# Output projection and FFN: four places for split weight strips in place of two

### What is the reference?

```python
def _swiglu(h, w1, w3, w2):
    return (jax.nn.silu(h @ w1) * (h @ w3)) @ w2
...
    h = x
    for i in range(DEPTH):
        a = _rmsnorm(h, mix_norm_g[i])
        j = i // N_MIXERS
        if i % N_MIXERS == 0:
            mix = _nsa_mixer(a, nsa_w_in[j], nsa_gate_b[j], nsa_cmp_pe[j], nsa_cmp_w1[j],
                             nsa_cmp_w2[j], nsa_w_out[j], slopes)
        else:
            mix = _stick_breaking_mixer(a, sb_w_in[j], sb_w_out[j])
        h = h + mix
        h = h + _swiglu(_rmsnorm(h, ffn_norm_g[i]), ffn_w1[i], ffn_w3[i], ffn_w2[i])
    return _rmsnorm(h, final_norm_g)
```

### What was edited?

The strips get four places. `WeightSlots` puts places 2 and 3 in the columns 0 to 511 of tiles that this stage uses only from column 720 on; there each strip lies as two rows of 2 KB in each partition, and all four places are addressed in that form. The semaphores of the loads are four; strips 2 and 3 are loaded at once, later ones when the low part of strip s - 4 is made. ScalarE and VectorE split strips 2 and 3 before they handle the first result, and then at each step the strip 3 further on in place of 1. On TensorE the first two strips of the FFN ran together, tile by tile; now these two and the third take seven tiles each, then come the two matmuls of the norm's sum, then the last tile of all three.

```diff
@@ -2827,6 +2827,36 @@
 MIDDLE_BANKS = (0, 1, 2, 3, 5, 6)
 
 
+SLOTS = 4
+
+
+class WeightSlots:
+
+    def __init__(self, m, tag):
+
+        t = SEQ * 4
+
+        def spare(name, base, pair, dt=F32):
+            return m.at(f"{name}{tag}", base, [P, KT, SEQ], dt)[:, 2 * pair:2 * pair + 2, 0:HALF]
+
+        def usual(tile):
+            return [tile[:, i].rearrange("p (a k) n -> p a (k n)", a=2) for i in range(2)]
+
+        room, low = m.big + KT * t, m.xr + KT * t
+        self.all32 = usual(m.W32) + [spare("w322", room, 0), spare("w323", room, 1)]
+        self.high = usual(m.WHI) + [spare("whi2", room, 2, F32R), spare("whi3", room, 3, F32R)]
+        self.low = usual(m.WLO) + [spare("wlo2", low, 0, F32R), spare("wlo3", low, 1, F32R)]
+
+    def strip(self, part, s, n):
+
+        return part[s % SLOTS][:, :, 0:n * P // 2]
+
+    def tile(self, part, s, n, k):
+
+        a, b = divmod(k, n // 2)
+        return part[s % SLOTS][:, a, b * P:(b + 1) * P]
+
+
 def recent_middle(nc, m, tag, span, w_out, w1, w3, w2, next_norm, loaded, retired, loads_too=None):
 
     t, n, cols = SEQ * 4, span.cols, span.all
@@ -2840,6 +2870,7 @@
     def spare(i):
         return room[:, i // 2, (i % 2) * n:(i % 2) * n + n]
 
+    w = WeightSlots(m, tag)
     sq, total, rstd, log = spare(0), spare(1), spare(2), spare(3)
     total_hi, total_lo = room_r[:, 2, 0:n], room_r[:, 2, n:2 * n]
     one, sil, prod, scaled_out = [[spare(a + i) for i in range(2)] for a in (6, 8, 10, 12)]
@@ -2880,8 +2911,9 @@
         @block.sync
         def _(sp):
             for s in range(2, N):
-                sp.wait_ge(low, s - 1)
-                sp.dma_start(m.W32[:, s % 2, 0:depth(s), :], source(s)).then_inc(loaded[s % 2], 16)
+                if s >= SLOTS:
+                    sp.wait_ge(low, s - SLOTS + 1)
+                sp.dma_start(w.strip(w.all32, s, depth(s)), source(s).rearrange("p (a k) n -> p a (k n)", a=2)).then_inc(loaded[s % SLOTS], 16)
                 kind, c, i = STRIPS[s]
                 if loads_too and kind == "up" and c == 1:
                     loads_too(sp, in_chunk(i))
@@ -2891,11 +2923,11 @@
             def split_high(s):
                 if s >= N:
                     return
-                act.wait_ge(loaded[s % 2], 16 * (s // 2 + 1))
-                if s >= 2:
-
-                    act.wait_ge(multiplied, s - 1)
-                nc.scalar.copy(m.WHI[:, s % 2, 0:depth(s), :], m.W32[:, s % 2, 0:depth(s), :]).then_inc(high, 1)
+                act.wait_ge(loaded[s % SLOTS], 16 * (s // SLOTS + 1))
+                if s >= SLOTS:
+
+                    act.wait_ge(multiplied, s - SLOTS + 1)
+                nc.scalar.copy(w.strip(w.high, s, depth(s)), w.strip(w.all32, s, depth(s))).then_inc(high, 1)
 
             def output_high(k):
                 nc.scalar.copy(o_hi[:, k, cols], m.proj[:, k, cols]).then_inc(oh, 1)
@@ -2933,8 +2965,10 @@
             split_high(1)
             for k in range(4, KT):
                 output_high(k)
+            split_high(2)
+            split_high(3)
             for s in range(1, N + 1):
-                split_high(s + 1)
+                split_high(s + SLOTS - 1)
                 kind, c, i = STRIPS[s - 1]
                 if kind == "out":
                     x_high(i)
@@ -2966,8 +3000,8 @@
                 if s >= N:
                     return
                 dve.wait_ge(high, s + 1)
-                nc.vector.tensor_tensor(m.WLO[:, s % 2, 0:depth(s), :], m.W32[:, s % 2, 0:depth(s), :],
-                                        m.WHI[:, s % 2, 0:depth(s), :].bitcast(F32), ALU.subtract).then_inc(low, 1)
+                nc.vector.tensor_tensor(w.strip(w.low, s, depth(s)), w.strip(w.all32, s, depth(s)),
+                                        w.strip(w.high, s, depth(s)).bitcast(F32), ALU.subtract).then_inc(low, 1)
 
             def output_low(k):
                 dve.wait_ge(oh, k + 1)
@@ -3017,9 +3051,11 @@
             split_low(1)
             for k in range(4, KT):
                 output_low(k)
+            split_low(2)
+            split_low(3)
             for s in range(1, N + 1):
                 drain(s - 1)
-                split_low(s + 1)
+                split_low(s + SLOTS - 1)
                 kind, c, i = STRIPS[s - 1]
                 if kind == "out":
                     x_low(i)
@@ -3040,9 +3076,9 @@
                     pe.wait_ge(drained, s - 5)
 
             def tile_products(s, k, hi, lo):
-                whi, wlo = m.WHI[:, s % 2, k, :], m.WLO[:, s % 2, k, :]
-                for n_, (w, x) in enumerate(((whi, hi), (whi, lo), (wlo, hi))):
-                    last = nc.tensor.matmul(bank(s), w, x[:, k, cols], start=(k == 0 and n_ == 0),
+                whi, wlo = w.tile(w.high, s, depth(s), k), w.tile(w.low, s, depth(s), k)
+                for n_, (part, x) in enumerate(((whi, hi), (whi, lo), (wlo, hi))):
+                    last = nc.tensor.matmul(bank(s), part, x[:, k, cols], start=(k == 0 and n_ == 0),
                                             stop=(k == depth(s) - 1 and n_ == 2))
                 return last
 
@@ -3054,19 +3090,19 @@
                         pe.wait_ge(ol, k + 1)
                     last = tile_products(s, k, o_hi, o_lo)
                 last.then_inc(multiplied, 1)
-            for k in range(KT):
+            early = [(s, k) for k in range(KT - 1) for s in (KT, KT + 1)] + [(KT + 2, k) for k in range(KT - 1)]
+            for s, k in early:
+                if not k:
+                    ready(s)
                 pe.wait_ge(xl, k + 1)
-                for s in (KT, KT + 1):
-                    if not k:
-                        ready(s)
-                    last = tile_products(s, k, m.XH, m.XL)
-                    if k == KT - 1:
-                        last.then_inc(multiplied, 1)
-                if k == KT - 3:
-                    pe.wait_ge(total_split, 2)
-                    nc.tensor.matmul(m.PS[:, 7, 0:n], m.ones[:], total_hi, start=True, stop=False)
-                    nc.tensor.matmul(m.PS[:, 7, 0:n], m.ones[:], total_lo, start=False, stop=True).then_inc(rooted, 1)
-            for s in range(KT + 2, N):
+                tile_products(s, k, m.XH, m.XL)
+            pe.wait_ge(total_split, 2)
+            nc.tensor.matmul(m.PS[:, 7, 0:n], m.ones[:], total_hi, start=True, stop=False)
+            nc.tensor.matmul(m.PS[:, 7, 0:n], m.ones[:], total_lo, start=False, stop=True).then_inc(rooted, 1)
+            pe.wait_ge(xl, KT)
+            for s in range(KT, KT + 3):
+                tile_products(s, KT - 1, m.XH, m.XL).then_inc(multiplied, 1)
+            for s in range(KT + 3, N):
                 kind, c, i = STRIPS[s]
                 ready(s)
                 down = kind == "down"
@@ recent_layers
-    w_loaded = sems(nc, tag, "wloaded0", "wloaded1")
+    w_loaded = sems(nc, tag, *[f"wloaded{i}" for i in range(SLOTS)])
+    kept = len(TAKEN)
...
-    retired = TAKEN[10:]
-    del TAKEN[10:]
+    retired = TAKEN[kept:]
+    del TAKEN[kept:]
```

### Where does the old version spend its time?

How to read it: one execution, slowest core, us unless ns; L and a number is a source line. 1 busy time by engine, 2 the same in 40 slices (tenths; PEclk the granted TensorE clock), 3 DMA queues, 4 the chain that set the end, 5 groups by cost and what they waited for, 6 DMA issues and landing times. The chain is left out here.

```text
span 956.5 us, 14830 instructions; the slowest of 8 cores (951.2 to 956.5 us)
## 1 busy us (share of the span) xinstructions
PE 874.4 (91%) x5575; PEld 799.8 (84%) x5575; DVE 635.7 (66%) x990; ACT 542.1 (57%) x903; POOL 210.0 (22%) x264
## 2 busy tenths in 40 slices
PE   4999999977999999997979999999977899899995
PEld 3788898976989888996979999999966799667774
DVE  5753542555878878785745565565658589688885
ACT  7441621356898989985444334433456565377674
POOL 4500000017585867641600000000000011100000
PEclk9999999996999999998989999999997899999998
DMA  8122341230000000001435566754432466179993
GB/s 262 33 69 64 114 121 45 88 112 16 1 12 1 13 1 2 1 2 45 135 108 154 157 195 220 233 159 160 141 98 71 143 211 207 59 224 308 321 317 129
DMA packets 43856, 113.62 MB, mean 119 GB/s; under 512 B 5488, under 2 KB 5792, under 8 KB 43776
## 3 DMA queue, kind: packets, MB, share of 16 engines
q1 hardware_dynamic: 42704, 110.54, 37.1%
q0 software_dynamic: 1072, 2.05, 1.0%
HBM read 112.05 MB, written 0.52 MB: 118 GB/s over the span
## 5 line engine op out<-in xcount | busy, mean ns | idle before, releaser
L2898 ACT CAST WHI<-W 128x1024 fp32r<-128x1024 f32 (+1 forms) x76 | 78.0, 1026 | 142.6 <-PE PS L3045 101.1
L147 PE MATMUL PS<-XH,WHI 128*128 128x512 f32 (+3 forms) x392 | 123.9, 356 | 24.8 <-DVE WLO L334 16.0
L147 PE MATMUL PS<-XL,WHI 128*128 128x512 f32 (+3 forms) x392 | 120.6, 348 | 0.0
L147 PE MATMUL PS<-XH,WLO 128*128 128x512 f32 (+3 forms) x392 | 120.4, 347 | 0.0
L2969 DVE TENSOR_TENSOR WLO<-W,WHI 128x1024 fp32r<-128x1024 f32 (+1 forms) x76 | 91.5, 1204 | 42.1 <-ACT WHI L2898 41.5
L329 ACT CAST WHI<-W 128x1024 fp32r<-128x1024 f32 (+1 forms) x45 | 46.6, 1037 | 119.3 <-PE PS L147 105.2
L3045 PE MATMUL PS<-XH,WHI 128*128 128x304 f32 x352 | 107.4, 305 | 5.9 <-DVE WLO L2969 5.9
L3045 PE MATMUL PS<-XH,WLO 128*128 128x304 f32 x352 | 107.5, 306 | 0.0
L3045 PE MATMUL PS<-XL,WHI 128*128 128x304 f32 x352 | 106.6, 303 | 0.0
L2636 DVE TENSOR_TENSOR rppr<-PS,rppr 128x384 fp32r<-128x384 f32 (+2 forms) x160 | 84.5, 559 | 27.6 <-ACT rppr L2421 27.3
L147 PEld LDWEIGHTS PS<-XH,WHI 128*128 128x128 f32 (+1 forms) x392 | 73.8, 194 | 34.4 <-issue 12.5
(11 more groups left out here) (380 smaller groups left out, 2185.3 us busy)
## 6 DMA issues: line engine op xcount, KB each, us to landing
lstridedr<-tail_w SPq DMA_DIRECT2D x69, 512.0 KB, 11.6
W<-w SPq DMA_DIRECT2D x60, 512.0 KB, 3.7
W<-nsa_in SPq DMA_DIRECT2D x20, 512.0 KB, 3.7
W<-sb_in SPq DMA_DIRECT2D x16, 512.0 KB, 4.7
H<-x SPq DMA_DIRECT2D x8, 512.0 KB, 11.7
W<-cmp_strips SPq DMA_DIRECT2D x8, 512.0 KB, 4.4
W<-nsa_out SPq DMA_DIRECT2D x8, 512.0 KB, 3.7
lstridedr<-sb_queries SPq DMA_DIRECT2D x8, 512.0 KB, 5.5
```

Of the source, the lines that this page charges most:

```text
L147: last = nc.tensor.matmul(out[:, span.psum(part)], w[:, k, :], x[:, k, part], start=(k == 0 and w is whi and x is xh), stop=(k == n - 1 an ...
L2898: nc.scalar.copy(m.WHI[:, s % 2, 0:depth(s), :], m.W32[:, s % 2, 0:depth(s), :]).then_inc(high, 1)
```

### How long did it take before?

| | before |
|---|---|
| median of 3 runs | 959.46 us (958.54 to 974.23) |
| the profiled execution | 958.04 us, span 956.5 us on core 7 |
| spans of the 8 cores | 951.2 to 956.5 us |
| busy share of the span | TensorE 91%, VectorE 66%, ScalarE 57%, GpSimd 22% |
| matmuls of this stage (L3045) | 447.8 to 709 us of the span |
| chain of waits, the line `PE PS L4294` of a later stage | 8% |

### What happened to the run time?

Faster: a run takes 1.2% less time than it did.

| | before | after |
|---|---|---|
| median | 959.0 us (4 runs) | 948.29 us (4 runs) |
| ratio, 95% interval | 1 | 0.9881 (0.9846 to 0.9917) |
| profiled span, slowest core | 956.5 us | 946.5 us |
| spans of the 8 cores | 951.2 to 956.5 us | 944.1 to 946.5 us |

The kernel became 1.2% faster: 10.7 us between the medians, with an interval of about 8 to 15 us. The forecast was 8.1 us.

What follows compares the result with a forecast made beforehand. The prediction took TensorE as the bound in the output projection and FFN. Of 8.8 us lost at the turn, 0.7 us would remain, so 959.5 - 8.1 = 951.4 us, with a range from 948 to 956 us.

Steps and rivals of the forecast that it cites:

- the turn: From output projection to FFN, 477 to 497 us: 82 matmuls need 11.2 us, so 8.8 us are lost and 8.1 us saved.
- the 0.7 us that the prediction kept back: Loss expected to remain at the turn after the change, including a gap of about 0.3 us before strip 12.
- The half clock: Lower TensorE clock behind each of two waits at the turn: most of the loss beyond 5.3 us, forecast to go.
- The steady part: Dense TensorE stretch from 497 us on, 0.137 us per matmul: four places were said to help nothing there.
- the three strips of seven tiles: Strips 8, 9 and 10 at the turn: 63 matmuls, 8.6 us, keeping TensorE busy from about 477.2 to 485.8 us.
- The strongest way to the other side: Slower VectorE and transfers, extra splits ahead of drains in the last chunk, saving eaten: 965 us; slower by over 2%, chance 0.02.
- the starting point: Time of the whole kernel before the change, taken as 959.5 us, from which the saving of 8.1 us was subtracted.

### Why was the prediction right about the turn and low on the whole?

**The main cause.** The kernel became 10.7 us faster (959.0 to 948.29 us, ratio 0.9881, interval 0.9846 to 0.9917) because the low parts of the strips that TensorE wants at the turn from the output projection to the FFN are made ahead. Before, TensorE stood idle twice, 2.4 and 2.9 us, and on the slowest core, core 7, ran at half clock behind both: 82 matmuls in 20 us at a mean clock of 0.83. After, 145 at 1.00. The stretch with the turn went from 61.9 to 53.65 us, mean of eight cores: 8.2 of the 9.7 us by which the mean span fell. With four places and TensorE's order left as it was before, it took as little (53.3 us on five of eight cores), so the places do it and not the new order.

**The turn: right in size.** The prediction worked out a loss of 8.8 us on core 7, of which 8.1 us should come back. On that core the stretch fell from 62.4 to 53.7 us, 8.7 us; nearly all the loss went. Of the 0.7 us that the prediction kept back, only the 0.3 us of a wait were given a reason: the logarithm, table load and exponential still stand ahead of a cast. 0.3 us of that wait were left, and with no such wait, in the variant with the old order, the stretch is 0.3 us shorter again.

**The clock: right.** The half clock was counted as a cost of the gaps and was forecast to go with them, and it did. By the Trainium skill, "TensorE: Matmul & The Clock Gate", section "Part 1: The HAM clock gate", the engine's clock has the two levels 1.2 and 2.4 GHz and follows how busy it has been; on core 7 the windows agree, 0.50 from 492 to 495 us behind a gap and 1.00 from 475 to 495 us with no gap. Other cores and runs do not all fit, as the last section shows.

**The steady part: wrong, the step that failed.** The prediction said that four places help nothing where TensorE is dense, since a strip of 3.3 us leaves room for a cast of 1.03 and a subtraction of 1.23 us. So it put this term at 0. It looked at a stretch from 497 to 530 us, which is dense, and took it for the whole FFN. Later, where the next stage's query weights are loaded between the strips, loads came late, ScalarE waited 26.3 us for weight loads on one core between 540 and 625 us, and TensorE got short waits on low parts on seven cores, up to 1.8 us. The stretch from the first to the last down strip fell from 170.3 to 168.7 us. With two places and those eight loads moved behind the last strip it was 169.2 us (one execution, on another chip), and the waits in that stretch of time were gone on all cores but one. With three places and the loads where they were it was 168.7 us. So the term that was put at 0 is 1.6 us, and late loads, which the lead of more places hides, explain most of it.

**What the order was credited with: wrong in the cause.** The prediction let the three strips of seven tiles keep TensorE busy until the root was made. The order is not needed: with four places and the old order (two strips tile by tile) the stretch took 53.3 us, a little less than the 53.6 us with the new one. With three places the new order even harms: 59.6 us in the mean and 959.0 us in all, against 955.12 us with four places on the same chip. Three places with the old order took 53.3 or 53.4 us on four of eight cores and came out at 0.9894 (0.9874 to 0.9914) of before, where three places with the new order had 0.9966 (0.9942 to 0.9991) on the same chip. The new order puts the norm's sum behind 63 matmuls in place of 36, so the exponential comes 3.7 us later, and the cast that stands behind it in ScalarE's order with it. Which strip is at the end of that chain decides: with two places it is strip 10, with three strip 11, with four strip 12, and only in the last case does the later root cost next to nothing, 0.3 us. What the new order would do with two places was not tried.

**The strongest way to the other side: did not come.** It was that strips in two pieces and extra splits make VectorE and the transfers slower. The subtraction stayed at 1.23 us and the cast at 1.04 us, and the strip transfers of the FFN took 4.0 to 4.2 us where they had taken 3.7 us, those of the projection 5.7 to 6.3 us where they had taken 3.7 us. Four places hide it: the projection's stretch stayed at 28.4 us.

**The rest of the difference.** The forecast time of 951.4 us was 3.1 us too high. 0.5 us of this is the starting point, 959.5 us in place of the median of 959.0 us, 1.6 us is the steady part, 0.1 us the turn; the remaining 0.9 us is not explained and of the size of the scatter: the stretches that the change does not touch moved by -0.5 to +0.6 us, and on another chip the same change gave 0.9912 (0.989 to 0.9934), 8.6 us. The range from 948 to 956 us had its lower end at the result, since it allowed for losses and for no gain outside the turn: the median is 948.29 us, and the ratio of 0.9881 on 959.0 us gives 947.6 us.

### What carries over to other kernels?

When a buffer gets more places, count for each in-order engine which piece of work ends up behind its longest fixed chain, and whether that piece is wanted before the chain is through; the number of places and the position of the chain's first link have to be judged together. A lead that is enough when loads come on time has no reserve when another stream of loads is mixed in, so look at every stretch that has other transfers before the steady part is called free. And a gap in TensorE is to be priced with the half clock behind it, which on core 7 made 5.3 us of idle time into a loss of 8.8 us.

### What did the runs show of the hardware that was not expected?

The same gap of 3.3 us cost different cores different amounts: with three places and the new order, core 0 ran at 0.50 from 488 to 492 us (17 starts) and core 5 at 1.00 (20 starts, though TensorE was busy only 2.75 of the 4 us); core 2 kept 1.00 as well, the other six fell. In the kernel before, all cores had the two gaps of the turn, but on cores 2, 3 and 5 the clock fell behind one of them only: their mean clock from 474 to 499 us was 0.93, where the other five had 0.80 to 0.86, and their turn took 60.5 to 60.7 us in place of 62.3 to 63.1 us.

The granted clock can also fall with no gap ahead of it. With four places and the old order, core 6 of one chip, TensorE windows:

```profile
540.00:560.00 20.00, 20.00 (x142) 0.94 0.74 230
560.00:575.00 15.00, 15.00 (x104) 0.90 0.65 212
575.00:600.00 25.00, 25.00 (x171) 0.89 0.70 221
600.00:640.00 40.00, 40.00 (x291) 1.00 0.51 159
```

The engine is busy all the time, and the stretch between the down strips is 172.2 us in place of 168.7. Other cores and runs had the dips elsewhere or not at all; no run here tells their cause. They may be why ratios on the other two chips do not line up with the stretches to better than some tenths of a per cent.

The pace of matmuls of 304 columns was 0.253 us at 0.50 and 0.138 us at 1.00, read from start to start; the 241 in 33 us, 0.137 us for each, have one more in them that was under way at the edge. Ten starts of the kernel before on core 7, at 0.50:

```profile
492.26 0.46 PE L3045 MATMUL PS<-XH,WHI 128*128 128x304 f32 x1
...
494.79 0.42 PE L3045 MATMUL PS<-XL,WHI 128*128 128x304 f32 x1
```

The Trainium skill, "TensorE: Matmul & The Clock Gate", section "Wait — 56ns, not 53.3ns?", has start-to-start as the columns over 1.2 GHz when cold and over 2.4 GHz plus about 2.5 ns when warm, 253 and 129 ns by that; the first agrees, the second is 9 ns below these rows, and the rows decide.
